# A router's logits and squares moved into TensorE's column groups, its selection written in two halves, its filling products left out

## The chip, the cores and the metric

One core of one Trainium2 chip runs the whole program in one launch. The metric is the device time of the launch in microseconds (us). The engines run their own instruction streams and meet at semaphores: TensorE (PE, with its weight loads as PEld), VectorE (DVE), ScalarE (ACT), GpSimd (POOL), and SyncE (SP), which here issues nearly all DMA transfers, in order.

## What is computed

A two-layer trunk over 256 tokens of width 1024. Layer 0 mixes with two kinds of attention, layer 1 with retention. Behind each mixer stands a mixture of experts with a router of two levels:

```
xt = rmsnorm(x, ln_ffn[layer])
g_logits = xt @ w_rg + b_rg                  # 4 groups
e_all = (xt @ w_re + b_re).reshape(t, 4, 8)  # 32 experts
g_sel = argmax(g_logits);  p_g = softmax(g_logits)[g_sel]
e_logits = e_all[g_sel]                      # the 8 experts of that group
top_p, top_j = top_k(softmax(e_logits), 2)
gate = p_g * top_p / sum(top_p)
out[token] = sum over its 2 experts of gate * (silu(x @ w_gate[e]) * (x @ w_up[e])) @ w_down[e]
x = x + out
```

All data is float32. Each expert has three matrices of 2 MB; with 32 experts and two layers that is 403 MB of weights, read once from device memory.

## The kernel before

**Weights.** A ring of 12 slots of 2 MB in on-chip memory takes the experts' matrices in the order gate, up, down, expert by expert (96 units a layer). SP issues a transfer (line 492) as soon as the slot's earlier unit was used; TensorE counts used units in the semaphore `moe_used`. The first 12 units of a layer are issued during the mixer before it, whenever a slot of the mixer falls free. Unit 12 waits for the first gate product of the layer to be finished.

**Mixer's end.** The output projection leaves the residual, turned (features in partitions, tokens in columns), in four PSUM banks `acc[0..3]`. Its products are done bank after bank (`OUT0:b`).

**Router, before.** `experts(l)` exists once for each engine.
- ACT squares bank b (`sq{b}`, line 1430), DVE multiplies it with the norm's gain into `xnT` (`xn{b}`, line 1797). In layer 1 ACT also copies the banks to `raw` (line 1433), since the banks are needed in untransposed form there.
- POOL adds the four blocks of squares to one (`sum{l}`, lines 625 and 626).
- TensorE makes the logits with the tokens as the stationary operand: for each of 8 blocks of 128 features and each of 2 halves of the tokens a product of 128x128 weights with 36 moving columns (line 955). A float32 product is two instructions in the trace. Ahead of the last 2 blocks (k = 6) it waits for POOL's sum and makes the sums of squares (line 671).
- ACT takes the root (`std`, line 1436), DVE the reciprocal (`rs`, line 1801), and scales the logits with it (line 1806).
- DVE's selection is a chain of small instructions (lines 1816 to 1835) that ends with `asg`, the choice of experts.
- Meanwhile TensorE turns `xnT` back to token rows (`tr`, line 965: 4 banks of 4 transposes), and ACT scales them by the reciprocal into `scaled_rows` (`xs`, line 1442). In layer 1 TensorE also turns `raw` back into `acc` (line 974); SP's 12th unit of that layer waits for this.
- From `asg` TensorE counts tokens for each expert (`ct`, `rk`: 5 products, lines 989 to 993). DVE makes the number of rounds, each token's place, and with `choose(0)` the selection matrix `sel` of the first group (line 1851), then the gates' shares; last it raises `g_copied` and others to 1 (line 1864).
- **Filling products** (`keep_running`, line 981): products whose result nobody reads. In layer 0 alone two of 512 columns stand ahead of the wait for `asg`; in both layers two of 256 columns stand behind the counting products.

**Experts.** For each group and each quad of 4 experts TensorE gathers the tokens (line 1081: `scaled_rows` times `sel`), ACT and DVE copy the result, then come gate and up products in four column groups of 32 (line 1097), the down product likewise (line 1130), and the combination into `acc` (line 1018 or 1025). The first gather of a layer waits for `sel_ready` and for `g_copied`.

Of the kernel before, what the change touches and what calls it, by code (L numbers as in the profile page):

```python
# [29 lines left out]
P = 128  # L30
# [28 lines left out]
for _n, _w in (("ident", 128), ("tri", 128), ("cos", 32), ("sin", 32), ("iota", 32), ("arg4", 4), ("arg8", 8),  # L59
               ("more", ROUNDS - 1), ("pick", 8), ("mla", 384), ("fox", 384)):  # L60
    CONSTS[_n] = (_at, _at + _w)
    _at += _w
# [20 lines left out]
def tables():  # L83
# [26 lines left out]
    put("pick", p[:, None] % 32 == np.arange(HEADS)[None, :])  # L110
# [13 lines left out]
def build(nc, x_in, w_in_e, ln_q_e, w_uq_e, ln_kv_e, w_ukv_e, w_out_e,  # L124
          w_out_o, w_gate, w_up, w_down, ln_f, gains_turned, w_router, b_small, units_o, consts, consts_odd, out):
    ctx = ExitStack()
    with ctx:
# [12 lines left out]
        AT_SMALL = AT_CONST + 384  # L140
        whole = sb("whole", [P, AT_SMALL + 1008])
# [9 lines left out]
        small = at(AT_SMALL, "small", [P, 1008])  # L151
# [61 lines left out]
        sq = at(AT_A + 2048, "squares", [P, 4, 2 * SEQ])  # L213
        rows = at(AT_A, "scaled_rows", [P, TC, DC, P])
# [41 lines left out]
        zlog = cut(16, "p (c h) -> p c h", c=TC)  # L256
        zabs = cut(16, "p (c h) -> p c h", c=TC)
        zexp = cut(16, "p (c h) -> p c h", c=TC)
        logf = cut(16, "p (c h) -> p c h", c=TC)
        cum = cut(16, "p (c h) -> p c h", c=TC)  # L260
# [5 lines left out]
        lg = cut(2 * NR, "p (c n) -> p c n", c=TC)  # L266
# [67 lines left out]
        def norm_steps(e):  # L334
            chunks = range(TC)
            transposed = [f"{e}:xT{i}" for i in range(4)]
            if e in ("ffn0", "ffn1"):
                copies = (lambda b: [f"{e}:raw{b}"]) if e == "ffn1" else (lambda b: [])
                return {"dve": [f"{e}:xn{b}" for b in range(4)] + [f"{e}:rs", f"{e}:lg"],
                        "act": sum([[f"{e}:sq{b}"] + copies(b) for b in range(4)], [])  # L340
                        + [f"{e}:std"] + [f"{e}:xs{n}" for n in range(4)]}
# [18 lines left out]
        router_pe = lambda l: ([f"ss{l}", f"lg{l}"] + [f"tr{l}:{n}" for n in range(4)] + (["raw"] if l else [])  # L360
# [24 lines left out]
        G = Steps([f"n{a}" for a in range(16)] + ["sum0", "gates0", "sum_odd", "sum1", "gates1"])  # L385
# [193 lines left out]
        def _(pool):  # L579
# [52 lines left out]
            sum_squares("ffn1", "sum1", sq)  # L632
# [4 lines left out]
        def _(pe):  # L637
# [307 lines left out]
            def experts(l):  # L945
# [11 lines left out]
                last.then_inc(pe_s, PE.done(f"lg{l}"))  # L957
                row_banks = (2, 3, 1, 2)
                for n in range(4):
                    if n == 2:  # L960
                        pe.wait_ge(act_s, A.at(f"{e_}:std"))
                    if n == 3:
                        pe.wait_ge(act_s, A.at(f"{e_}:xs0"))
# [3 lines left out]
                    last.then_inc(pe_s, PE.done(f"tr{l}:{n}"))  # L967
                if l == 1:
# [10 lines left out]
                def keep_running(bank, n, cols):  # L979
                    for _ in range(n):  # L980
                        nc.tensor.matmul(wk[bank][:, 0:cols], ident, small[:, 0:cols], start=True, stop=True)
# [9 lines left out]
                nc.tensor.matmul(wk[0][:, 0:32], C("tri"), a_[0], start=True, stop=True)  # L991
                nc.tensor.matmul(wk[0][:, 32:64], C("tri"), a_[1], start=True, stop=False)
                nc.tensor.matmul(wk[0][:, 32:64], all_ones, a_[0], start=False, stop=True).then_inc(pe_s, PE.done(f"rk{l}"))
                pe.wait_ge(act_s, A.at(f"{e_}:xs3"))
                keep_running(1, 2, 256)
# [5 lines left out]
                with pe.Fori(0, nr) as r:  # L1001
                    for i in range(GROUPS):
# [67 lines left out]
                        pe.wait_ge(m["sel_ready"], it + 1)  # L1070
                        for e in range(PER):
                            n_ = it * PER + e
                            quad = e // 4
                            if e % 4 == 0:

                                pe.wait_ge(m["g_copied"], it * 2 + (quad + 1))
# [190 lines left out]
        def _(act):  # L1267
# [69 lines left out]
            nc.scalar.activation(pick[:, :], C("pick"), ACT.Copy)  # L1337
# [87 lines left out]
            def experts(l, arrived):  # L1425
                m = M[l]
                e_ = f"ffn{l}"
                for b in range(4):
                    arrived(b)
                    nc.scalar.activation(sq[:, b, :], acc[b], ACT.Square).then_inc(act_s, A.done(f"{e_}:sq{b}"))  # L1430
                    if l == 1:
# [3 lines left out]
                act.wait_ge(pe_s, PE.at(f"ss{l}"))  # L1435
                nc.scalar.activation(std, wk[1][:, 0:2], ACT.Sqrt, scale=1.0 / D, bias=eps[:, 0:1]
                                     ).then_inc(act_s, A.done(f"{e_}:std"))
                act.wait_ge(dve_s, V.at(f"{e_}:rs"))
                for n, bank in enumerate((2, 3, 1, 2)):
# [164 lines left out]
        def _(dve):  # L1604
# [186 lines left out]
            def experts(l):  # L1791
# [3 lines left out]
                for b in range(4):  # L1795
# [3 lines left out]
                       ).then_inc(dve_s, V.done(f"{e_}:xn{b}"))  # L1799
                dve.wait_ge(act_s, A.at(f"{e_}:std"))  # L1800
# [3 lines left out]
                dve.wait_ge(pe_s, PE.at(f"lg{l}"))  # L1804
                for c in range(TC):
                    last = stt(lg[:, c, :], wk[0][:, c * 64:c * 64 + NR], rstd[:, c:c + 1], br[:, l, :],
                               ALU.mult, ALU.add)
# [263 lines left out]
```

## Time and profile before

| | |
|---|---|
| time, median of 3 runs | 1233.09 us (1232.99 to 1234.89) |
| the profiled execution: its time, its span | 1236.42 us, 1234.6 us |
| busy PE, PEld, DVE, ACT, POOL | 942.6, 740.0, 333.7, 278.7, 45.6 us |
| DMA | 456.45 MB, mean 370 GB/s |
| granted TensorE clock, mean | 0.903 of full speed |

Span is the time from the first to the last instruction. A granted clock of 1.00 stands for 2.4 GHz, 0.50 for 1.2 GHz. Busy shares are means over stages with different limits.

### The profile page before, as it was taken

The numbers are of one execution on the slowest core, as the hardware profiler recorded it, in microseconds if no ns is written. First come the engines' busy times: TensorE is split into PE (matmuls) and PEld (weight loads), VectorE is DVE, ScalarE is ACT, GpSimd is POOL, SyncE is SP. The second block draws the span as 40 slices with busy tenths as digits, with TensorE's granted clock in tenths as the row PEclk, the third lists the DMA queues.
The fourth block names the chain that finished last, engine by engine and source line by source line (L and its number), as shares of the span: only waits on it lengthen the run. The fifth ranks groups of instructions, "written<-read, shape, count | busy, mean of one in ns | idle before, by whom it ended". The sixth has DMA issues, their size and how long they took to land.

```text
span 1234.6 us, 29215 instructions
## 1 busy us (share of the span) xinstructions
PE 942.6 (76%) x13270; PEld 740.0 (60%) x13270; DVE 333.7 (27%) x713; ACT 278.7 (23%) x545; POOL 45.6 (4%) x68
## 2 busy tenths in 40 slices
PE   9999878757676665667999999968857565657655
PEld 7878757645455454546898888846635344535443
DVE  3666312101111111113764654312201111111112
ACT  5654411100000000003644445511100000000002
POOL 1043100000000000000100000100000000000000
PEclk9999899878797888879999999989988798978888
DMA  9657799999999999999964534999999999999995
GB/s 329 250 191 287 305 428 425 426 425 426 426 428 424 427 426 425 427 426 423 408 235 151 204 137 150 411 426 427 424 426 426 426 427 427 426 426 427 425 426 229
DMA packets 40381, 456.45 MB, mean 370 GB/s; under 512 B 4784, under 2 KB 5952, under 8 KB 13888
## 3 DMA queue, kind: packets, MB, share of 16 engines
q1 hardware_dynamic: 40032, 454.01, 88.4%
q8 instruction: 105, 1.72, 0.6%
q0 software_dynamic: 224, 0.55, 0.2%
q14 instruction: 20, 0.16, 0.0%
HBM read 453.50 MB, written 1.05 MB: 368 GB/s over the span
## 4 chain that ended last, share of the span: by engine, by line
DMA 45%; PE 43%; another core or an unknown queue 4%; DVE 3%; issue 2%; ACT 1%; POOL 1%; SPq 0%; DVEq 0%; PEldq 0%; ACTq 0%; POOLq 0%
DMA ring<-in_w_gate 19%; DMA ring<-in_w_up 12%; DMA ring<-in_w_down 12%; PE wk L1097 10%; PE wk L1130 4%; PE wk L655 3%; PE wk L659 3%; PE wk L658 3%; DMA ring<-in_units_o 2%; PE wk L1081 2%; PE total L655 2%; PE total L659 2%; PE total L658 2%; PE wk L642 1%
## 5 line engine op out<-in xcount | busy, mean ns | idle before, releaser
L1097 PE MATMUL wk<-ring,xg 128*32 128x128 f32 x8192 | 297.0, 306 | 154.0 <-DMA ring<-in_w_up 69.7
L1097 PEld LDWEIGHTS wk<-ring,xg 128*32 128x32 f32 x8192 | 255.3, 124 | 203.5 <-DMA ring<-in_w_gate 86.8
L1130 PE MATMUL wk<-ring,hidT 128*32 128x256 f32 x2048 | 155.8, 454 | 110.4 <-DMA ring<-in_w_down 78.4
L1130 PEld LDWEIGHTS wk<-ring,hidT 128*32 128x32 f32 x2048 | 71.1, 126 | 179.3 <-issue 156.6
L1892 DVE TENSOR_TENSOR hid<-wk,act_g 128x128 f32<-128x128 f32 x64 | 24.0, 375 | 415.7 <-ACT act_g L1468 415.7
L1468 ACT ACTIVATE act_g<-wk 128x128 f32<-128x128 f32 x64 | 17.8, 278 | 443.6 <-PE wk L1097 443.6
L1482 ACT ACTIVATE ye<-wk 32x256 f32<-32x256 f32 x124 | 46.3, 374 | 275.3 <-PE wk L1130 274.6
L1906 DVE COPY ye<-wk 32x256 f32<-32x256 f32 x124 | 52.6, 424 | 200.4 <-PE wk L1130 199.6
L1643 DVE TENSOR_TENSOR slot_parts<-ring,slot_parts 128x1024 fp32r<-128x1024 f32 (+1 forms) x82 | 98.2, 1246 | 26.3 <-ACT slot_parts L1316 26.1
L1316 ACT ACTIVATE slot_parts<-ring 128x1024 fp32r<-128x1024 f32 (+1 forms) x82 | 83.0, 1070 | 36.0 <-PE wk L655 18.8
L1081 PEld LDWEIGHTS wk<-sel,scaled_rows 128*128 128x128 f32 x512 | 61.9, 200 | 11.7 <-issue 9.4
L1081 PE MATMUL wk<-sel,scaled_rows 128*128 128x128 f32 x512 | 63.7, 285 | 3.9 <-PE wk L1130 2.4
L655 PE MATMUL wk<-slot_parts,x_high 128*128 128x512 f32 x128 | 52.1, 407 | 0.6 <-DVE rotated_b L1948 0.6
L659 PE MATMUL wk<-slot_parts,x_low 128*128 128x512 f32 x128 | 49.9, 390 | 0.0
L658 PE MATMUL wk<-slot_parts,x_high 128*128 128x512 f32 x128 | 49.8, 389 | 0.0
L1018 PE MATMUL total<-gT,ye 128*128 128x256 f32 (+1 forms) x128 | 34.4, 427 | 3.1 <-DVE ye L1906 3.1
L1025 PE MATMUL total<-ye,gT 128*128 128x512 f32 (+1 forms) x64 | 31.9, 641 | 3.2 <-DVE ye L1906 3.2
L1018 PEld LDWEIGHTS total<-gT,ye 128*128 128x128 f32 (+1 forms) x128 | 26.7, 214 | 10.9 <-issue 6.8
L1881 DVE COPY xg<-wk 128x512 f32<-128x512 f32 x16 | 11.1, 692 | 77.7 <-PE wk L1081 77.7
L597 POOL TENSOR_SCALAR xn<-xn,small 128x128 f32<-128x128 f32 (+1 forms) x32 | 24.9, 791 | 82.3 <-DVE small L1738 80.0
L655 PEld LDWEIGHTS wk<-slot_parts,x_high 128*128 128x128 f32 x128 | 24.1, 188 | 6.3 <-issue 1.0
L658 PEld LDWEIGHTS wk<-slot_parts,x_high 128*128 128x128 f32 x128 | 24.1, 188 | 5.5 <-issue 1.0
(306 smaller groups left out, 1164.9 us busy)
## 6 DMA issues: line engine op xcount, KB each, us to landing
ring<-in_w_gate SPq DMA_DIRECT2D x64, 2048.0 KB, 49.5
ring<-in_w_up SPq DMA_DIRECT2D x64, 2048.0 KB, 49.7
ring<-in_w_down SPq DMA_DIRECT2D x62, 2048.0 KB, 50.0
ring<-in_units_o SPq DMA_DIRECT2D x11, 2048.0 KB, 8.8
ring<-in_w_out_o SPq DMA_DIRECT2D x4, 2048.0 KB, 7.6
ring<-in_w_in_e SPq DMA_DIRECT2D x3, 2048.0 KB, 17.1
ring<-in_w_out_e SPq DMA_DIRECT2D x2, 2048.0 KB, 16.8
ring<-in_w_down SPq DMA_DIRECT2D x4, 1024.0 KB, 47.5
```

The lines of the kernel that those rows point to most:

```text
L655: ins = nc.tensor.matmul(dst, sh, mh, start=(k == 0 and first), stop=False, skip_group_check=True)
L658: nc.tensor.matmul(dst, sh, ml, start=False, stop=False, skip_group_check=True)
L659: last = nc.tensor.matmul(dst, sl, mh, start=False, stop=(k == n - 1 and last_one), skip_group_check=True)
L1018: last = nc.tensor.matmul(turned_total[j], ye[rows, j * P:(j + 1) * P], gT[rows, :], start=False, stop=False, skip_group_check=True)
L1025: last = nc.tensor.matmul(acc[2 * c + hf][:, :], gT[rows, tok(c)], ye[rows, hf * 512:(hf + 1) * 512], start=False, stop=False, skip_group_ ...
L1081: last = nc.tensor.matmul(b[:, k * P:(k + 1) * P], rows[:, c, 4 * half + k, :], sel[:, c, 4 * quad:4 * quad + 4, :].rearrange("p e s -> p ...
L1097: last = nc.tensor.matmul(wk[0][32 * j:32 * j + 32, part * P:(part + 1) * P], xe[:, k, :], w_[:, k, j * P:(j + 1) * P], start=(k == 0), st ...
L1130: last = nc.tensor.matmul(wk[3][32 * j:32 * j + 32, 0:256], hidT[:, k, :], wd[:, k, j * 256:(j + 1) * 256], start=(k == 0), stop=(k == 3))
L1316: nc.scalar.activation(part[h_slot][:, cols], ring[u_slot][:, cols], ACT.Copy).then_inc(done, 1)
L1482: last = nc.scalar.activation(ye[q, j * 256:(j + 1) * 256], wk[3][32 * j:32 * j + 32, 0:256], ACT.Copy)
L1643: tt(part[u_slot][:, cols], ring[u_slot][:, cols], part[h_slot][:, cols].bitcast(F32), ALU.subtract).then_inc(done, 1)
L1906: last = nc.vector.tensor_copy(ye[q, j * 256:(j + 1) * 256], wk[3][32 * j:32 * j + 32, 0:256])
```

## The change

- The logits are made the other way round: the router's weights are stationary, 256 tokens move, and the results are partial sums in four column groups. Experts' logits go to PSUM bank `wk[0]`, the groups' logits and the sums of squares (a stationary matrix `row4` with ones in its fifth column) to `wk[1]`: 24 products in place of 16 and 2. Blocks 0 to 3 go to column groups 0 to 3; blocks 4 to 7 go to two column groups for each kind of product.
- DVE and ACT copy both banks to `sums`. Four products with `pick`, a matrix that adds the four partial sums, turn them to token rows in `wk[1]`. Root, reciprocal and scaling come after these.
- POOL's sums of squares for the two routers go.
- The first bank of transposes goes ahead of the `pick` products, the others behind them.
- `keep_running` goes, in both layers.
- `choose` writes `sel` in two halves of 4 experts, each with its own step of `sel_ready`, and TensorE waits for a half at each quad. DVE's own wait is for both.
- Constants grow by 56 columns for each partition, and `lg` shares its place with vectors of layer 0.

```diff
-            sum_squares("ffn0", "sum0", sq)
             gating(0)
...
-                for k in range(DC):
-                    if k == 6:
-                        pe.wait_ge(pool_s, G.at(f"sum{l}"))
-                        sums_of_squares(wk[1], sq).then_inc(pe_s, PE.done(f"ss{l}"))
-                    pe.wait_ge(dve_s, V.at(f"{e_}:xn{k // 2}"))
-                    for c in range(TC):
-                        last = nc.tensor.matmul(wk[0][:, c * 64:c * 64 + NR], xnT[:, k, tok(c)], wr[:, l, k, :],
-                                                start=(k == 0 and c == 0), stop=(k == DC - 1), skip_group_check=True)
...
+                def stream(j, i, weights, moving, last=False):
+                    rows_ = slice(32 * j, 32 * j + weights.shape[-1])
+                    ins = nc.tensor.matmul(wk[i][rows_, 0:SEQ], weights, moving, start=(i, j) not in opened, stop=last,
+                                           skip_group_check=True)
...
+                def squares_of(k, j):
+                    stream(j, 1, C("row4"), sq[:, k // 2, (k % 2) * SEQ:(k % 2 + 1) * SEQ])
+                def experts_of(k, j):
+                    return stream(j, 0, wr[:, l, k, GROUPS:], xnT[:, k, :])
+                def groups_of(k, j):
+                    return stream(j, 1, wr[:, l, k, 0:GROUPS], xnT[:, k, :])
+                for b in range(2):
+                    pe.wait_ge(act_s, A.at(f"{e_}:sq{b}"))
+                    pe.wait_ge(dve_s, V.at(f"{e_}:xn{b}"))
+                for part in (squares_of, experts_of, groups_of):
+                    for k in range(4):
+                        part(k, k)
+                for b in range(2, 4):
+                    pe.wait_ge(act_s, A.at(f"{e_}:sq{b}"))
+                    squares_of(2 * b, 0)
+                    squares_of(2 * b + 1, 1)
+                    pe.wait_ge(dve_s, V.at(f"{e_}:xn{b}"))
+                    experts_of(2 * b, 2)
+                    experts_of(2 * b + 1, 3)
+                    groups_of(2 * b, 0)
+                    last = groups_of(2 * b + 1, 1)
+                last.then_inc(pe_s, PE.done(f"st{l}"))
...
+                turn_rows(0)
+                pe.wait_ge(act_s, A.at(f"{e_}:sums"))
+                pe.wait_ge(dve_s, V.at(f"{e_}:sums"))
+                for c in range(TC):
+                    nc.tensor.matmul(wk[1][:, c * 64:c * 64 + 32], sums[:, 0, tok(c)], C("pick"), start=True, stop=True)
+                    last = nc.tensor.matmul(wk[1][:, c * 64 + 32:c * 64 + 40], sums[:, 1, tok(c)], C("pick")[:, 0:8],
+                                            start=True, stop=True)
+                last.then_inc(pe_s, PE.done(f"lg{l}"))
+                turn_rows(1)
+                turn_rows(2)
+                pe.wait_ge(act_s, A.at(f"{e_}:xs0"))
+                turn_rows(3)
...
-                if l == 0:
-                    pe.wait_ge(dve_s, V.at(f"{e_}:lg"))
-                    keep_running(0, 2, 512)
                 pe.wait_ge(act_s, A.at(f"{e_}:xs1"))
                 pe.wait_ge(dve_s, V.at(f"asg{l}"))
...
                 pe.wait_ge(act_s, A.at(f"{e_}:xs3"))
-                keep_running(1, 2, 256)
...
+                act.wait_ge(pe_s, PE.at(f"st{l}"))
+                nc.scalar.activation(sums[:, 1, :], wk[1][:, 0:SEQ], ACT.Copy).then_inc(act_s, A.done(f"{e_}:sums"))
+                act.wait_ge(pe_s, PE.at(f"lg{l}"))
+                nc.scalar.activation(std, wk[1][:, 0:2 * 64].rearrange("p (c n) -> p c n", c=TC)[:, :, NR], ACT.Sqrt,
+                                     scale=1.0 / D, bias=eps[:, 0:1]).then_inc(act_s, A.done(f"{e_}:std"))
...
+                dve.wait_ge(pe_s, PE.at(f"st{l}"))
+                nc.vector.tensor_copy(sums[:, 0, :], wk[0][:, 0:SEQ]).then_inc(dve_s, V.done(f"{e_}:sums"))
                 dve.wait_ge(act_s, A.at(f"{e_}:std"))
...
+                    for quad in range(2):
+                        for c in range(TC):
+                            e = i * PER + 4 * quad
+                            pl = place[:, c, e:e + 4][:, :, None].broadcast_to([P, 4, SLOTS])
+                            ins = tt(sel[:, c, 4 * quad:4 * quad + 4], pl, slots, ALU.is_equal)
+                        ins.then_inc(m["sel_ready"], 1)
```

## Rows read from the trace of the kernel before

**Rows 1.** The page, span in 40 slices: busy tenths of the DMA engines.

```profile
DMA  9657799999999999999964534999999999999995
```

**Rows 2.** Windows: from:to, length, busy time by engine, PEclk, DMA share, GB/s.

```profile
146.00:152.00 6.00, 6.00 (x134) 5.52 (x136) 1.45 (x3) 1.88 (x2) 0.32 (x1) 1.00 0.32 87
...
156.00:540.00 384.00, 262.98 (x4976) 200.40 (x4972) 55.90 (x141) 33.89 (x94) 0.00 (x0) 0.86 1.01 426
...
800.00:803.00 3.00, 2.19 (x67) 1.80 (x66) 0.40 (x2) 0.28 (x1) 0.00 (x0) 1.00 0.82 273
```

**Rows 3.** Timeline of SP: start, length, issue; the first unit behind each router.

```profile
150.31 0.33 SPq L492 DMA_DIRECT2D ring<-in_w_gate  x1
...
799.73 0.33 SPq L492 DMA_DIRECT2D ring<-in_w_gate  x1
```

**Rows 4.** Chain that ended last, layer 0's router: start, length, work.

```profile
129.30 0.13 PE total L659
...
132.74 0.73 POOL squares L626
...
134.25 1.76 PE wk L955 x8
...
139.47 2.38 PE wk L981 x4
...
144.53 3.84 PE wk L1081 x32
```

**Rows 5.** The same chain, layer 1's router.

```profile
780.37 0.29 issue
...
783.92 0.94 PE wk L955 x8
...
785.41 3.91 ACT scaled_rows L1442 x4
...
789.39 0.38 PE wk L989 x2
...
790.03 0.20 DVE small L1839
...
792.32 5.46 PE wk L1081 x32
```

**Rows 6.** Timeline of DVE: selection's end in layer 0, its ends in layer 1.

```profile
140.43 0.22 DVE L1835 TENSOR_TENSOR asg<-tmp,small 128x64 f32<-128x64 f32 x1
...
785.40 0.16 DVE L1816 TENSOR_REDUCE small<-small 128x2 f32<-128x8 f32 x1
...
789.02 0.23 DVE L1835 TENSOR_TENSOR asg<-tmp,small 128x64 f32<-128x64 f32 x1
```

**Rows 7.** Timeline of all engines: durations of work like the new work.

```profile
154.16 1.93 PE L1130 MATMUL wk<-ring,hidT 128*32 128x256 f32 x32 [1.38 <-DVE hidT L1895]
...
783.96 0.26 ACT L1436 ACTIVATE small<-wk,small 128x2 f32<-128x2 f32 x1 [1.61 <-PE wk L671]
784.25 0.17 DVE L1801 RECIPROCAL small<-small 128x2 f32<-128x2 f32 x1 [2.53 <-ACT small L1436]
...
784.95 0.42 DVE L1806 SCALAR_TENSOR_TENSOR small<-wk,small 128x36 f32<-128x36 f32 x2 [0.53 <-PE wk L955]
...
803.21 0.39 DVE L1899 COPY gT<-wk 128x256 f32<-128x256 f32 x1
```

**Rows 8.** Windows around both routers; the third number from the end is the clock.

```profile
132.00:133.50 1.50, 0.02 (x1) 0.00 (x0) 0.00 (x0) 0.00 (x0) 1.38 (x2) 1.00 1.04 404
134.00:140.50 6.50, 6.50 (x28) 5.94 (x28) 3.95 (x23) 3.75 (x5) 0.00 (x0) 0.50 1.02 427
...
785.50:789.50 4.00, 3.19 (x29) 2.74 (x27) 3.33 (x20) 3.98 (x5) 0.00 (x0) 1.00 1.01 432
789.50:792.50 3.00, 2.29 (x15) 1.84 (x16) 2.12 (x11) 2.97 (x8) 0.06 (x1) 1.00 1.03 431
792.70:796.00 3.30, 3.30 (x17) 3.30 (x17) 0.76 (x2) 1.52 (x3) 1.24 (x5) 0.50 0.99 422
```

More of the change, by code:

```diff
@@ L59 @@
 for _n, _w in (("ident", 128), ("tri", 128), ("cos", 32), ("sin", 32), ("iota", 32), ("arg4", 4), ("arg8", 8),
-               ("more", ROUNDS - 1), ("pick", 8), ("mla", 384), ("fox", 384)):
+               ("more", ROUNDS - 1), ("pick", 32), ("row4", 32), ("mla", 384), ("fox", 384)):
     CONSTS[_n] = (_at, _at + _w)
@@ L213, in build @@
         sq = at(AT_A + 2048, "squares", [P, 4, 2 * SEQ])
+        sums = at(AT_A, "router_sums", [P, 2, SEQ])
         rows = at(AT_A, "scaled_rows", [P, TC, DC, P])
@@ L255, in build @@
         share2 = cut(TC * GROUPS, "p (c g) -> p c g", c=TC)
[L256 to L260, printed above, removed]
+        forget = cut(80)
+        zlog, zabs, zexp, logf, cum = (forget[:, 16 * i:16 * i + 16].rearrange("p (c h) -> p c h", c=TC) for i in range(5))
+        lg = forget[:, 0:2 * NR].rearrange("p (c n) -> p c n", c=TC)
         mx = cut(2 * DEEP, "p (b c) -> p b c", b=DEEP)
@@ L338, in norm_steps @@
                 copies = (lambda b: [f"{e}:raw{b}"]) if e == "ffn1" else (lambda b: [])
-                return {"dve": [f"{e}:xn{b}" for b in range(4)] + [f"{e}:rs", f"{e}:lg"],
+                return {"dve": [f"{e}:xn{b}" for b in range(4)] + [f"{e}:sums", f"{e}:rs", f"{e}:lg"],
                         "act": sum([[f"{e}:sq{b}"] + copies(b) for b in range(4)], [])
-                        + [f"{e}:std"] + [f"{e}:xs{n}" for n in range(4)]}
+                        + [f"{e}:sums", f"{e}:std"] + [f"{e}:xs{n}" for n in range(4)]}
             act = sum([[f"{e}:sa{c}", f"{e}:std{c}"] for c in chunks], [])
@@ L359, in build @@
         att_pe += ["O7"]
-        router_pe = lambda l: ([f"ss{l}", f"lg{l}"] + [f"tr{l}:{n}" for n in range(4)] + (["raw"] if l else [])
+        router_pe = lambda l: ([f"st{l}", f"tr{l}:0", f"lg{l}", f"tr{l}:1", f"tr{l}:2", f"tr{l}:3"] + (["raw"] if l else [])
                                + [f"ct{l}", f"rk{l}"])
@@ L384, in build @@
                   + N["ffn1"]["dve"] + router_dve(1) + N["fin"]["dve"])
-        G = Steps([f"n{a}" for a in range(16)] + ["sum0", "gates0", "sum_odd", "sum1", "gates1"])
+        G = Steps([f"n{a}" for a in range(16)] + ["gates0", "sum_odd", "gates1"])
         def wide(s):
@@ L957, in experts @@
[L957 to L963, printed above, removed]
+                opened = set()
+                def stream(j, i, weights, moving, last=False):
+                    rows_ = slice(32 * j, 32 * j + weights.shape[-1])
+                    ins = nc.tensor.matmul(wk[i][rows_, 0:SEQ], weights, moving, start=(i, j) not in opened, stop=last,
+                                           skip_group_check=True)
+                    opened.add((i, j))
+                    return ins
@@ L1336, in _ @@
             act.wait_ge(const_in, 16)
-            nc.scalar.activation(pick[:, :], C("pick"), ACT.Copy)
+            nc.scalar.activation(pick[:, :], C("pick")[:, 0:HEADS], ACT.Copy)
             link(nc.scalar.activation(nc_parts[:, :], const[:, 0:SEQ], ACT.Copy, scale=0.0))
@@ L1434, in experts @@
                                              ).then_inc(act_s, A.done(f"{e_}:raw{b}"))
-                act.wait_ge(pe_s, PE.at(f"ss{l}"))
-                nc.scalar.activation(std, wk[1][:, 0:2], ACT.Sqrt, scale=1.0 / D, bias=eps[:, 0:1]
-                                     ).then_inc(act_s, A.done(f"{e_}:std"))
+                act.wait_ge(pe_s, PE.at(f"st{l}"))
[3 more added lines that the diff above has]
+                                     scale=1.0 / D, bias=eps[:, 0:1]).then_inc(act_s, A.done(f"{e_}:std"))
                 act.wait_ge(dve_s, V.at(f"{e_}:rs"))
-                for n, bank in enumerate((2, 3, 1, 2)):
+                for n, bank in enumerate((2, 3, 0, 2)):
                     c, half = n // 2, n % 2
```

43 lines of the change are left out of this document (18 added, 25 removed).

## Prediction

> **What bounds the kernel now.** I read the page first. Its row of DMA slices [rows 1] is full in two long stretches, the experts of the two layers, and the windows say at what rate: 426 GB/s from 156 to 540 us [rows 2]. In these stretches the weight stream sets the time, so the order of work between two experts is worth nothing there. What can be gained or lost lies at each stretch's beginning. The 12 units issued ahead are all the ring holds; when they have landed, the stream stands still until the first gate product of the layer frees a slot. So I looked for the moment the stream runs dry. In layer 0 the window from 146 to 152 us moved 87 GB/s in place of 426: 6 x (1 - 87/426) = 4.8 us are lost, and the next unit is issued at 150.31 [rows 2, 3]. In layer 1 the window from 800 to 803 moved 273 GB/s: 3 x (1 - 273/426) = 1.1 us lost, next issue at 799.73 [rows 2, 3]. Hence the rule for the sum: a router that frees its first slot earlier gains one for one, up to 4.8 us in layer 0 and 1.1 us in layer 1; one that frees it later loses one for one. All behind it is shifted: the later stages start from the last units of the stream.
>
> Then the chain that ended last, for what lies between the mixer's last product and the first gather. Layer 0: last product ends at 129.43, POOL's sum of squares ends at 133.47, the last logits end at 136.01, the first filling products run from 139.47 to 141.85, the gather starts at 144.53 [rows 4]: 15.10 us from mixer to gather. Layer 1: the last product ends at 780.37, the logits at 784.86, the gather starts at 792.32 [rows 5]: 11.95 us. The reader should see that POOL's sum is a step of the chain in layer 0 and none in layer 1, where TensorE goes from the logits' first products to their last without a pause.
>
> Last the clock. In layer 0 TensorE stood idle from 132.0 to 133.5, waiting for POOL, and then ran at 1.2 GHz from 134 to 140.5 [rows 8]. After long work there, the filling products included, it was back at 2.4 GHz and the gather took 3.84 us [rows 4]. In layer 1 the clock stayed at 2.4 GHz until 792.5 and fell to 1.2 for 792.7 to 796, in the gather, which took 5.46 us [rows 5, 8]: 1.62 us more than in layer 0.
>
> **The change, part by part.** The new path from the mixer's last product to the gather, at 2.4 GHz:
> - *Streams.* Four column groups of 256 moving columns: 16 products of that shape (32 instructions) took 1.93 us [rows 7], 0.48 for a round of four. Blocks 0 to 3 are three rounds. For each of the last two banks, squares and experts fill one round and groups another: four more. 7 x 0.48 = 3.38 us. Lower bound: 24 products packed without a hole, 6 rounds, 2.90. Upper bound: in the last two banks only pairs run together, 9 rounds, 4.34. I take 3.38, since products of this shape do overlap. Squares and `xnT` of the last bank are ready before their turn: ACT and DVE work bank by bank while the streams run.
> - *Copies to `sums`*, DVE and ACT side by side: 0.39, as a DVE copy of this shape took [rows 7], and 0.04 for the hand-over; ACT's should be like it. 0.43. The first four transposes cover this.
> - *`pick` products*: 8 instructions with 128x128 weights and few columns, like the last 8 of the logits: 0.94 [rows 5].
> - *Root, reciprocal, scaling.* Before, root and reciprocal lay beside the logits; now they follow them. Root to reciprocal 784.25 - 783.96 = 0.29 and 0.04 to start, reciprocal with its own wait 0.2, scaling to selection 785.40 - 784.95 = 0.45 [rows 6, 7]: 0.98.
> - *Selection* 785.40 to 789.25: 3.85 [rows 6]. *Counting* until DVE reads it, 790.03 - 789.25: 0.78. *From there to the gather*, 792.32 - 790.03: 2.29 [rows 5, 6].
> - *`choose` in halves*: two more DVE instructions ahead of the gather. They carry the same elements, so the bounds are 0 and 2 x 0.22, a small DVE instruction [rows 6]; I take 0.10. Nothing is gained by the first half being ready: the first gather also waits for `g_copied`, which DVE raises after both halves and the shares. Later groups' halves are made inside the stream-bound stretch; that stretch hides them (without it, 0.10 a group).
>
> Sum: 3.38 + 0.43 + 0.94 + 0.98 + 3.85 + 0.78 + 2.29 + 0.10 = 12.75 us, 12.80 with a hand-over at the start. Layer 0: 129.43 + 12.80 = 142.23, **2.30 earlier** than 144.53. The filling products' part in that: before, the counting products waited for them from 140.65 (end of `asg` [rows 6]) to 141.85. Layer 1 keeps its 0.29 of issue [rows 5]: 780.66 + 12.80 = 793.46, **1.14 later** than 792.32. There nothing waited for POOL, and the two-step sum with the root behind it is longer.
>
> What the path pays for an idle TensorE. In layer 0 the last transposes wait for ACT's first row copy (3.91/4 = 0.98 [rows 5]) after the reciprocal, so they end near 136.3; `asg` comes near 139.1. That is 2.8 us without a product, then five small ones, then 2 us of nothing. Before, 1.5 us of idling were followed by 1.2 GHz. So:
> - *The gather of layer 0 at 1.2 GHz for a part*: between 0 and, all of it at 1.2, 3.84 x (1.76/0.94 - 1) = 3.35; the ratio is that of the same 8 logits instructions at the two clocks [rows 4, 5]. I take layer 1's 1.62, a gather after such a pause.
> - *Counting products of layer 0*, ten instructions with few columns: at the pace of the same 8 logits instructions, 10/8 x (1.76 - 0.94) = 1.03 more at 1.2 GHz, and 0 at 2.4. I take 1.03, since the pause ahead of them, 2.8 us, is nearest to the 1.5 us that the low clock followed.
> - *Layer 1*: the gather was at 1.2 GHz already with its two filling products, so I take no difference. Bounds: back to 3.84 (-1.62) or all at 1.2 (7.19 - 5.46 = +1.73).
>
> Off the path: POOL's freed time is idle time. SP's 12th unit of layer 1 is issued some 0.5 us later, with about 10 us of stream still queued, so it costs nothing; ACT's row copies and table loads end before DVE needs them. The 56 columns of constants are 28.7 KB at the head of SP's queue: 0.07 us at 426 GB/s, or 0 where the start's filler hides it; I take 0.1 with the rounding.
>
> Layer 0: -2.30 + 1.62 + 1.03 = +0.35. Layer 1: +1.14. Start: +0.1. Together **+1.6 us**. The profiled execution's 1236.42 becomes 1238.0; it lies 3.3 above the median, so the median of 1233.09 becomes **1234.7**.
>
> **The rivals.**
> 1. *The clock is low longer* (slower). At 1.2 GHz through one whole gather (+1.73) and also for the counting products of layer 1 (+1.03): 1.6 + 2.8 = +4.4, 1237.5. It decides from 0.9 us more than my sum. For it: TensorE has less to do than in either router before. Against it: layer 1 held 2.4 GHz from 785.5 to 789.5 [rows 8], when it had little but transposes, which the change keeps. The Trainium skill (TensorE: Matmul & The Clock Gate, section Part 4: PE-mode transpose) says that transposes do not count as busy in the way that products do and do not bring the full clock. By that rule layer 1's clock would be low from the counting on and the time would be this rival's; the trace's 1.00 in that window does not bear the rule out, so I leave it the chance of a quarter together with the rest of this rival.
> 2. *Pairs of column groups don't overlap in the last two banks*: 9 rounds, +0.97 a layer, 1.6 + 1.9 = +3.5, 1236.6. Against it: the four groups did overlap in every down product.
> 3. *The clock holds* (faster): both gathers take 3.84 and counting runs at 2.4 GHz: -2.30 + 1.14 - 1.62 + 0.1 = -2.7, 1230.4. For it: the streams keep TensorE dense to 132.8, where POOL's wait broke it before. Against it: the pause after that is longer.
> 4. *The path of layer 1 is hidden by the stream*: that would need units still in flight at 800; the window of 273 GB/s says there were none. It would give 1.6 - 1.1 = +0.5, and is inside my own case.
>
> **How the numbers follow.** A measurement of this kernel can tell 0.2% from no change, 2.5 us. My case 0.54 (its own range 1232.7 to 1235.6), rival 1 0.23, rival 2 0.08, rival 3 and what I didn't see on that side 0.15. Faster 0.15, same 0.56, slower 0.29: rivals 1 and 2 fall just beyond the upper bound but for a small part. The range goes from near rival 3 to just past rival 1: 1230.8 to 1237.8.
>
> **What would show it.** Right: streams done 3.4 us after the mixer, gather of layer 0 starting at 142 to 143.5 and of layer 1 near 793.5 (relative to the mixer's end, 13 us each), a low clock in both gathers, the first issue behind each router near the old one in layer 0, one us later in layer 1, and the dry spells of the stream changed by just that. Wrong: a gather of layer 0 at 2.4 GHz, or streams of 4.3 us, or a counting step that is late in layer 1.

## The result and the profile after

| | before | changed |
|---|---|---|
| median of 5 runs | 1233.56 us (1232.99 to 1234.89) | 1238.62 us (1236.97 to 1239.97) |
| ratio, 95% interval | | 1.0035 (1.0024 to 1.0047) |
| the profiled execution: its time, its span | 1236.42, 1234.6 us | 1239.97, 1237.9 us |

The change made the kernel slower, by 5.1 us in the medians and by 0.35%, 4.3 us (3.0 to 5.8), in the ratio, which is not the quotient of the two medians. The median lies 0.8 us over the upper end of the range.

The page's row of DMA slices stayed full in the same two stretches, compare [rows 1]:

```profile
DMA  9547799999999999999963534999999999999995
```

The windows at the beginnings of the two stretches, to be read beside [rows 2], and the first issue behind each router (timeline of SP), beside [rows 3]:

```profile
146.00:153.00 7.00, 7.00 (x120) 6.52 (x122) 1.10 (x3) 1.88 (x2) 0.00 (x0) 0.84 0.38 129
157.00:540.00 383.00, 261.93 (x4956) 197.70 (x4949) 56.29 (x146) 33.62 (x93) 0.00 (x0) 0.87 1.01 426
800.00:806.00 6.00, 5.77 (x143) 5.01 (x142) 0.69 (x1) 0.94 (x2) 0.00 (x0) 0.98 0.54 172
```
```profile
151.71 0.33 SPq L491 DMA_DIRECT2D ring<-in_w_gate  x1
...
803.30 0.33 SPq L491 DMA_DIRECT2D ring<-in_w_gate  x1
```

The first unit of layer 0 is issued 1.40 us later than before (151.71 against 150.31), the first of layer 1 3.57 us later (803.30 against 799.73). In layer 1 the dry spell grew from 1.1 to 6 x (1 - 172/426) = 3.6 us. The 3.57 hold the 1.40 of layer 0. Between and behind these two points nothing changed by more than 0.3 us. From layer 0's first issue to the end of layer 1's mixer it was 780.37 - 150.31 = 630.06 us before and is 781.71 - 151.71 = 630.00; from layer 1's first issue to the end of the span it was 434.9 and is 434.6. So the whole difference of the two spans, 3.3 us, was made in the two routers and the first gathers: from the mixer's end to the first issue layer 0 took 1.05 us longer and layer 1 2.24. What a router does to the time can therefore be read from four numbers: how long after its mixer each layer's gather starts, and how long that gather takes. They don't give the whole time: in the 16 profiles below, the span less the two times to the first issue lies between 1192.4 and 1194.8 us, and that spread of 2.4 us comes from elsewhere.

The chain that ended last, layer 0's router, beside [rows 4]:

```profile
129.66 0.12 PE total L656
...
129.84 3.22 PE wk L951 x48
...
134.74 0.27 ACT small L1463
...
139.30 0.23 DVE asg L1863
...
139.67 0.60 PE wk L1015 x2
...
142.28 0.90 DVE sel L1881 x4
...
143.81 5.95 PE wk L1106 x32
```

And layer 1's, beside [rows 5]:

```profile
781.71 0.40 issue
782.11 3.22 PE wk L951 x48
785.33 0.59 PE wk L985 x4
785.93 0.38 PE wk L993 x2
...
787.00 0.27 ACT small L1463
...
787.95 0.16 DVE small L1844
...
791.56 0.23 DVE asg L1863
...
792.58 0.20 DVE small L1867
...
793.54 0.90 DVE sel L1881 x4
...
795.08 6.27 PE wk L1106 x32
```

The reader should see three things. The streams (line 951) took 3.22 us, near the 3.38 worked out for them. The counting products (line 1015) took 0.60 us for the first two instructions in layer 0, where the old kernel took 0.38 in layer 1. And both gathers are long: 5.95 and 6.27 us, where before they took 3.84 and 5.46 [rows 4, 5]. The clock in the windows around them, beside [rows 8]:

```profile
130.00:137.50 7.50, 6.26 (x72) 4.32 (x64) 3.77 (x18) 3.33 (x6) 0.00 (x0) 1.00 0.99 370
138.50:148.00 9.50, 6.50 (x30) 6.43 (x30) 4.00 (x19) 5.69 (x12) 1.44 (x6) 0.50 0.95 404
...
785.00:793.00 8.00, 6.33 (x54) 5.43 (x50) 4.83 (x26) 6.12 (x11) 0.00 (x0) 1.00 1.01 428
793.50:800.00 6.50, 4.92 (x23) 4.95 (x24) 2.20 (x11) 3.76 (x5) 1.45 (x6) 0.50 1.02 436
```

In layer 0 TensorE held 2.4 GHz through streams, summing products and transposes, and ran at 1.2 GHz from 138.5 to 148: counting products and most of the gather. In layer 1 the low stretch is 793.5 to 800, and of TensorE's work it takes in most of the gather alone.

### The profile page after: what moved, and what is told of

The parts are those of the page before. It is cut to its first block, busy times and chain, and to the rows that moved or that the text cites. A ratio compares the mean times of both kernels' runs of the same rounds, so it can differ in the third digit from the quotient of the medians.

```text
span 1237.9 us, 29293 instructions
## 1 busy us (share of the span) xinstructions
PE 943.1 (76%) x13298; PEld 738.9 (60%) x13298; DVE 335.9 (27%) x735; ACT 279.6 (23%) x547; POOL 36.5 (3%) x60
## 3 DMA queue, kind: packets, MB, share of 16 engines
HBM read 453.53 MB, written 1.05 MB: 367 GB/s over the span
## 4 chain that ended last, share of the span: by engine, by line
PE 45%; DMA 41%; another core or an unknown queue 6%; DVE 4%; issue 2%; ACT 1%; POOL 0%; DVEq 0%; PEldq 0%; ACTq 0%; POOLq 0%
DMA ring<-in_w_gate 15%; DMA ring<-in_w_up 12%; DMA ring<-in_w_down 12%; PE wk L1122 11%; PE wk L1155 6%; PE wk L652 3%; PE wk L656 3%; PE wk L655 3%; DMA ring<-in_units_o 2%; PE wk L1106 2%; PE total L652 2%; PE total L656 2%; PE total L655 2%; PE wk L639 1%
## 5 line engine op out<-in xcount | busy, mean ns | idle before, releaser
L1122 PE MATMUL wk<-ring,xg 128*32 128x128 f32 x8192 | 302.7, 309 | 149.4 <-DMA ring<-in_w_up 74.4
L1122 PEld LDWEIGHTS wk<-ring,xg 128*32 128x32 f32 x8192 | 260.2, 124 | 201.1 <-DMA ring<-in_w_up 85.6
L1106 PEld LDWEIGHTS wk<-sel,scaled_rows 128*128 128x128 f32 x512 | 64.4, 207 | 13.3 <-issue 9.3
L1043 PE MATMUL total<-gT,ye 128*128 128x256 f32 (+1 forms) x128 | 31.6, 401 | 3.1 <-DVE ye L1936 3.1
L652 PE MATMUL wk<-x_high,slot_parts 128*128 128x256 f32 x96 | 27.4, 285 | 0.0
```

The source lines that it names most:

```text
L652: ins = nc.tensor.matmul(dst, sh, mh, start=(k == 0 and first), stop=False, skip_group_check=True)
L1043: last = nc.tensor.matmul(turned_total[j], ye[rows, j * P:(j + 1) * P], gT[rows, :], start=False, stop=False, skip_group_check=True)
L1106: last = nc.tensor.matmul(b[:, k * P:(k + 1) * P], rows[:, c, 4 * half + k, :], sel[:, c, 4 * quad:4 * quad + 4, :].rearrange("p e s -> p ...
L1122: last = nc.tensor.matmul(wk[0][32 * j:32 * j + 32, part * P:(part + 1) * P], xe[:, k, :], w_[:, k, j * P:(j + 1) * P], start=(k == 0), st ...
```

## The experiments

Two theories were put against each other. The clock theory: the loss comes from running counting products and gathers at 1.2 GHz, since the filling products are gone. The path theory: it comes from the longer sequence of copy, summing product, root and scaling.

All kernels ran beside the kernel before on the same chip, but not all on one chip, so that versions from different rounds are compared by their ratios rather than by their medians. Medians are of 7 to 12 runs (5 in the first and third row), ratios are to the kernel before with their 95% intervals. In the table, "to gather" is the start of the first gather less the end of the mixer's last product, and "to issue" the same for the first weight unit, both from the one profiled execution of each kernel. The time of that execution stands beside the median, since it can lie up to 3 us from it.

| version | median us | profiled us | ratio | layer 0: to gather, gather, to issue | layer 1: to gather, gather, to issue |
|---|---|---|---|---|---|
| before, first profile | 1233.56 | 1236.42 | | 15.10, 3.84, 20.88 | 11.94, 5.46, 19.35 |
| before, second profile | | 1234.53 | | 14.56, 3.84, 20.34 | 12.34, 3.84, 18.12 |
| changed | 1238.62 | 1239.97 | 1.0035 (1.0024 to 1.0047) | 14.03, 5.95, 21.93 | 13.37, 6.27, 21.59 |
| changed, filling put back | 1233.21 | 1232.38 | 1.0001 (0.9989 to 1.0013) | 13.02, 3.81, 18.78 | 13.36, 3.81, 19.12 |
| the same, second time | 1233.64 | 1232.69 | 1.0001 (0.9989 to 1.0013) | 13.03, 3.81, 18.78 | 13.36, 3.81, 19.11 |
| before, no filling | 1236.00 | 1236.68 | 1.0018 (1.0009 to 1.0027) | 14.56, 6.66, 23.16 | 11.93, 5.47, 19.34 |
| changed, selection whole | 1238.22 | 1239.20 | 1.0034 (1.0022 to 1.0046) | 13.81, 6.48, 22.23 | 13.17, 6.67, 21.78 |
| filling in layer 0 alone | 1235.44 | 1235.15 | 1.0017 (1.0008 to 1.0025) | 13.03, 5.43, 20.41 | 13.36, 3.81, 19.11 |
| filling in layer 1 alone | 1236.18 | 1237.71 | 1.0023 (1.0013 to 1.0034) | 14.03, 6.48, 22.45 | 13.41, 3.81, 19.16 |
| filling by transposes | 1233.18 | 1233.22 | 0.9994 (0.9985 to 1.0003) | 13.04, 3.81, 18.79 | 13.37, 3.81, 19.13 |
| new in 0, old in 1 | 1234.37 | 1232.82 | 0.9996 (0.9987 to 1.0005) | 13.02, 3.81, 18.77 | 12.64, 3.81, 18.39 |
| old in 0, new in 1 | 1235.73 | 1234.31 | 1.0019 (1.0008 to 1.0030) | 13.87, 3.81, 19.62 | 13.36, 3.81, 19.11 |
| new in 0, old in 1, 4 of 512 | 1235.17 | 1233.34 | 1.0008 (0.9999 to 1.0017) | 13.63, 3.81, 19.38 | 12.15, 3.81, 17.91 |
| new in 0, old in 1, 3 of 256 | 1233.86 | 1235.06 | 0.9999 (0.9989 to 1.0009) | 13.04, 3.81, 18.79 | 14.28, 3.81, 20.03 |
| old in both, 3 of 256 | 1233.65 | 1233.65 | 0.9996 (0.9987 to 1.0005) | 14.81, 3.81, 20.57 | 12.56, 3.81, 18.31 |
| transposes, selection whole | 1233.80 | 1234.15 | 0.9994 (0.9985 to 1.0002) | 12.79, 3.84, 18.57 | 13.14, 3.84, 18.92 |

**The filling products put back into the changed kernel.** They go to other banks than before, since the counting products now lie in `wk[1]`.

```diff
+                def keep_running(bank, n, cols):
+                    for _ in range(n):
+                        nc.tensor.matmul(wk[bank][:, 0:cols], ident, small[:, 0:cols], start=True, stop=True)
+                if l == 0:
+                    pe.wait_ge(dve_s, V.at(f"{e_}:lg"))
+                    keep_running(1, 2, 512)
                 pe.wait_ge(act_s, A.at(f"{e_}:xs1"))
...
                 pe.wait_ge(act_s, A.at(f"{e_}:xs3"))
+                keep_running(0, 2, 256)
```

> The changed kernel with the filling products of before put back, as many as before (layer 0: two of 512 columns ahead of the wait for the choice of experts; both layers: two of 256 columns behind the counting products). Clock theory (the change loses because TensorE runs at 1.2 GHz in the gathers and counting products): most of layer 0's loss comes back, the gather of layer 0 near 3.84 us in place of 5.95, counting products at 2.4 GHz, the first weight unit of layer 0 issued near 149 us in place of 151.7; total 2 to 3.5 us under the changed kernel, at 1235 to 1236.5. Path theory (it loses because the new sequence of copy, summing product, root and scaling is longer): no more than 0.5 us under the changed kernel, 1238 or more.

It took 1233.21 us, 5.0 us under the changed kernel with the whole selection, which ran on the same chip in the same rounds (1238.22); by the ratios, 1.0001 against 1.0034, it is 4.1 us. That is more than the clock theory asked for, and the path theory is out: path and halves are still in this version. Timeline of TensorE, layer 0, then the window around it:

```profile
136.08 1.88 PE L1014 MATMUL wk<-small,const 128*128 128x512 f32 x4
138.84 0.38 PE L1022 MATMUL wk<-asg,small 128*128 128x32 f32 x2 [0.88 <-DVE asg L1871]
...
139.95 1.11 PE L1014 MATMUL wk<-small,const 128*128 128x256 f32 x4
141.98 3.81 PE L1114 MATMUL wk<-sel,scaled_rows 128*128 128x128 f32 x32 [0.92 <-DVEq L1902]
```
```profile
137.00:142.00 5.00, 3.19 (x18) 1.97 (x16) 3.74 (x21) 4.94 (x12) 0.00 (x0) 1.00 0.99 424
```

With the filling products (line 1014) in the two waits the clock stays at 2.4 GHz, the counting products start with 0.38 in place of 0.60, and the gather takes 3.81. The first unit goes out 18.78 us behind the mixer in place of 21.93. A second run, beside the last version below, was to be 0.5 us over that version; it gave the same ratio as the first, 1.0001, and no difference among the three.

> The changed kernel with the filling products put back, a second time, beside the best version on the same chip. Theory: 0.5 us over the best version, 0.3 to 0.8 us under the kernel before. Rival: no difference among the three.

**The kernel before without its filling products.** Both `keep_running` calls and the wait ahead of the first are taken out of it.

> The kernel before without its filling products, all else as it was. Clock theory: the gather of layer 0 at 1.2 GHz for a part or all of it (5.5 to 7.2 us in place of 3.84), less the 1.2 us that the counting products waited for the filling ones; layer 1's gather low as well, in executions where it was at 2.4 GHz; 1 to 3.5 us over the kernel before, 1234.5 to 1237. Path theory: the filling products held up the counting products, so without them it is up to 1 us under the kernel before.

It lost 0.18%, 2.2 us. The counting products no longer waited 1.2 us behind `asg`, but the gather of layer 0 ran nearly whole at 1.2 GHz (timeline of TensorE, then window):

```profile
143.50 6.66 PE L1077 MATMUL wk<-sel,scaled_rows 128*128 128x128 f32 x32 [1.64 <-DVEq L1860]
```
```profile
143.00:149.00 6.00, 5.50 (x26) 5.51 (x27) 1.24 (x6) 4.09 (x5) 1.45 (x6) 0.50 0.65 279
```

So by the ratios the filling products are worth 2.2 us with the old router and 4.1 us with the new one (5.0 by the medians). Without them TensorE stood idle for 2.60 us ahead of layer 0's counting products with the new router and for 1.33 us with the old one; that this is why they are worth more is likely, but not shown.

**The selection matrix made whole.** The diff's part in `choose` and the two waits on `sel_ready` are undone, the rest of the change stays.

> The changed kernel with the selection matrix made whole again (two instructions of 256 elements in place of four of 128, one step of the semaphore). Both theories: 0.1 to 0.3 us under the changed kernel, since DVE took 0.90 us for the four in place of 0.76 ahead of each first gather; not to be told from it by the time, only by the row. A third theory, that the halves or their waits cost inside the experts' loop too: 1 us or more under it.

The row shows 0.2 us a layer (to gather 13.81 against 14.03, 13.17 against 13.37), the time shows nothing: 1.0034 against 1.0035. The halves aren't the loss, and no gain from them is to be seen.

**The kernel before, a second profile.**

> The kernel before, unchanged, for a second profile. Its profiled execution took 1236.42 us, 3 us over its median; if layer 1's gather at 1.2 GHz (5.46 us) belonged to that execution and not to the kernel, this one shows a gather near 3.84 us in layer 1 and a span near 1231.5 to 1233; if it belongs to the kernel, 5 to 6 us again.

Its layer 1 (timeline of TensorE):

```profile
792.87 3.84 PE L1081 MATMUL wk<-sel,scaled_rows 128*128 128x128 f32 x32 [0.70 <-DVEq L1864]
```

The 5.46 us of [rows 5] belonged to that one execution. With a gather of 3.84 the span is 1232.7, and 5.2 us lie between it and the changed kernel's 1237.9. That this is nearly the difference of the medians is in part luck: both executions lie about 1 us over their medians. The clock fell in this execution too, but earlier, while TensorE worked on transposes (lines 965 and 974), and the gather still started 12.34 us behind the mixer (timeline of TensorE, windows):

```profile
784.83 3.38 PE L965 MATMUL wk<-const,xnT 128*128 128x128 f32 x16
788.00 2.19 PE L974 MATMUL total<-const,residual_turned 128*128 128x128 f32 x16
```
```profile
785.20:788.50 3.30, 3.30 (x18) 3.30 (x17) 2.96 (x19) 2.75 (x3) 0.00 (x0) 0.50 1.00 427
788.60:790.00 1.40, 1.40 (x15) 1.40 (x14) 0.69 (x4) 1.38 (x3) 0.00 (x0) 1.00 1.06 456
```

**Filling in one layer alone.** From here on the versions share one source, in which each layer can have either router, and filling products by number: `PRE` of 512 columns ahead of the wait for `asg`, `POST` of 256 columns behind the counting products. All keep the selection in halves unless said.

```diff
+OLD = []            # layers with the router of before
+PRE = {0: 2}        # filling in layer 0 alone; the other version: PRE = {}, POST = {1: 2}
+POST = {0: 2}
```

> The new router in both layers, filling products in layer 0 alone (two of 512 and two of 256 columns), none in layer 1. Theory (each layer's gather pays for itself; layer 1 lost 2.5 us of the 5 by its clock): gather of layer 0 near 3.84 us, of layer 1 near 6.3; 2 to 2.5 us over the kernel with filling in both layers, at 1235.3 to 1235.8. Rival (layer 1's clock falls with or without its filling products, as in the first profile of the kernel before): the same as with filling in both, 1233.2 to 1233.8.

> The new router in both layers, filling products in layer 1 alone (two of 256 columns). Theory (the two layers' losses add up, 3.1 us of them in layer 0 by the profiles): 2.7 to 3.2 us over the version with filling in both, near 1236.2; gather of layer 0 at 5.4 to 6.7 us. Rival (layer 0's filling does little, the loss is layer 1's): within 1 us of the version with filling in both.

The medians are 2.2 us (no filling in layer 1) and 3.0 us (none in layer 0) over the version with both, and add up to about 5; by the ratios it is 2.0 and 2.7 us, together 4.7 against the 4.1 of both. That is what was expected of the times. What was expected of the first version's gathers did not come: its profiled execution had them the other way round, 5.43 in the filled layer and 3.81 in the unfilled one (timeline of TensorE):

```profile
143.01 5.43 PE L1146 MATMUL wk<-sel,scaled_rows 128*128 128x128 f32 x32 [0.93 <-DVEq L1944]
...
793.50 3.81 PE L1146 MATMUL wk<-sel,scaled_rows 128*128 128x128 f32 x32 [1.87 <-DVEq L1944]
```

That execution took 1235.15 us, near its version's median, so no row shows that the 2 us of this version are lost in layer 1's gather. All 16 profiles together say more: of the first gathers with filling ahead of them 2 of 24 were slow (5.43 and 5.46 us), of those without 7 of 8 (5.47 to 6.67). The filling makes the low clock in the gather rarer, it doesn't rule it out. The second version's profile agrees with its median: counting products and gather of layer 0 are slow.

```profile
139.52 0.60 PE L1054 MATMUL wk<-asg,small 128*128 128x32 f32 x2 [2.61 <-DVE asg L1913]
...
143.66 6.48 PE L1146 MATMUL wk<-sel,scaled_rows 128*128 128x128 f32 x32 [1.83 <-DVEq L1944]
```

**Filling by transposes.** The products of the filling are replaced by transposes of one 128x128 block, 16 for two of 512 columns and 8 for two of 256, in about the same TensorE time.

```diff
-                        nc.tensor.matmul(wk[bank][:, 0:cols], ident, small[:, 0:cols], start=True, stop=True)
+                        for i in range(cols // 64):
+                            nc.tensor.transpose(wk[bank][:, (i % 4) * P:(i % 4 + 1) * P], small[:, 0:P], ident)
```

> The new router in both layers with its waits filled as in the version with the filling products put back, but by transposes of 128x128 (16 in place of two products of 512 columns, 8 in place of two of 256, about the same time on TensorE). If any work on TensorE holds the clock: as with the products, near 1233.2 us, both gathers near 3.8 us in most executions. If the rule of the Trainium skill holds that transposes do not count as busy as products do: as without filling, 1237 to 1238.5 us, the gather of layer 0 at 5.4 to 6.7 us.

1233.18 us, not to be told from the filling by products (ratio 0.9994 against 1.0001). Timeline of TensorE and window, layer 0:

```profile
136.97 1.91 PE L1046 MATMUL wk<-const,small 128*128 128x128 f32 x16
...
140.85 1.07 PE L1046 MATMUL wk<-const,small 128*128 128x128 f32 x8
142.89 3.81 PE L1147 MATMUL wk<-sel,scaled_rows 128*128 128x128 f32 x32 [0.97 <-DVEq L1945]
```
```profile
137.00:142.00 5.00, 4.06 (x36) 3.61 (x34) 3.77 (x22) 4.95 (x11) 0.00 (x0) 1.00 1.00 428
```

The filling by transposes kept the clock at 1.00 as the products do. The Trainium skill (TensorE: Matmul & The Clock Gate, section Part 4: PE-mode transpose) says that the full clock does not engage for transposes, as they do not count as busy in the same way. These float32 transposes don't bear that out, here or in the second profile of the kernel before: there the clock also rose, from 0.50 to 1.00, while TensorE had nothing but transposes (785.2 to 790.0).

**The two routers mixed.** New in layer 0 and old in layer 1 (`OLD = [1]`), the reverse (`OLD = [0]`), both with `PRE = {0: 2}`, `POST = {0: 2, 1: 2}`.

> The new router in layer 0 and the router of before in layer 1, both with the filling products of before. Theory (POOL's sum was on the path in layer 0 alone, and with the clock held the new router is worth 2.3 us there and costs 1.1 to 1.4 us in layer 1): about 2.3 us under the kernel before, near 1231.5; first weight unit of layer 0 issued near 147.7 as with the filling put back, gather of layer 1 12 us behind the mixer. Rival (the new router gains nothing even with the clock held, and the median with the filling put back was equal to the one before for that reason): the same as the kernel before, within 0.7 us.

> The other way round: the router of before in layer 0, the new one in layer 1, both with the filling products of before. Theory: 1.1 to 1.4 us over the kernel before, near 1235, the gather of layer 1 starting 13.3 us behind the mixer's last product in place of 12. Rival: the same as the kernel before, within 0.7 us.

The first failed its expectation: 0.9996 in place of some 0.998; its rival, the same as before within 0.7 us, is what came. The second lost as expected: 1.0019 is 2.3 us (1.0 to 3.7), and the gather of layer 1 started 13.36 us behind the mixer. The rows say why so little is left. The new router's path is the same in all profiles with the clock held, the selection in halves and no more filling than before: 13.02 to 13.04 us to the gather in layer 0, 13.36 to 13.41 in layer 1. The old one's is not. In layer 0 it was 15.10, 14.56, 14.81 and here 13.87 us: here the low clock began only at 135 us, so that the last logits and the first filling products were faster than in [rows 4] (chain that ended last):

```profile
134.68 1.24 PE wk L963 x8
...
139.03 1.72 PE wk L1045 x4
```

So what the new router saves on the way to layer 0's gather is between 0.9 and 2.1 us, by the execution.

**More filling.** New in 0 and old in 1 with `PRE = {0: 4}`; the same with `PRE = {0: 2}`, `POST = {0: 3, 1: 3}`; and the old router in both with the latter.

> As the version with the new router in layer 0 and the old one in layer 1, with four filling products of 512 columns in place of two in layer 0, in a wait of some 2 us ahead of the choice of experts. Theory: two were enough, so the same median within 0.5 us, perhaps with fewer late executions. Rival: with two the clock still falls in part of the executions; then the median is 0.5 to 1 us lower.

> The new router in layer 0, the old one in layer 1, with three filling products of 256 columns in place of two behind the counting products in both layers (they end before the gather can start). Theory (what is left between this version and the sum of its parts is that the clock still falls in some executions): 0.5 to 1.5 us under the kernel before, 1232.5 to 1233.5. Rival (two were as good, the rest of the spread has other sources): the same as with two, 1233.6 to 1234.4.

> The router of before in both layers with three filling products of 256 columns in place of two behind the counting products. Theory (layer 1's gather falls to 1.2 GHz in part of the executions of the kernel before, at 1.6 us each): 0.3 to 0.8 us under the kernel before. Rival (the fall in the first profile was one execution in many): the same as the kernel before.

None is told from the kernel before, so the gains that were expected of the last two didn't show. Four products of 512 columns are too many: they end behind `asg`, and the gather starts at 13.63 in place of 13.02. The version with three of 256 shows what the old router can lose in layer 1 (timeline of TensorE, window):

```profile
781.74 1.90 PE L963 MATMUL wk<-small,xnT 128*128 128x36 f32 x8
783.44 3.79 PE L973 MATMUL wk<-const,xnT 128*128 128x128 f32 x16
...
792.31 3.81 PE L1146 MATMUL wk<-sel,scaled_rows 128*128 128x128 f32 x32 [0.50 <-DVEq L1944]
```
```profile
781.50:787.50 6.00, 6.00 (x29) 5.73 (x30) 3.55 (x21) 2.85 (x4) 0.00 (x0) 0.50 1.01 429
```

The clock fell among its logits, and the gather started 14.28 us behind the mixer in place of 11.9 to 12.6.

**The version that the others point to.** New router in both layers, filling by transposes (16 in layer 0, 12 behind the counting products in both), selection whole.

> The new router in both layers, its waits filled by transposes (16 ahead of the choice of experts in layer 0, 12 behind the counting products in both layers), the selection matrix whole. Theory (with the clock held the new router is worth 0.8 to 2 us in layer 0 and costs about 1 in layer 1, and the halves cost 0.15 to 0.2 us a layer): 0.3 to 0.5 us under the version with transposes and halves, near 1232.8, 1 us under the kernel before. Rival (what is gained lies within the spread of the clock, nothing is left to gain): the same as the kernel before, within 0.5 us.

The rows are the best of the new router (12.79 and 13.14 us to the gather, 0.23 to 0.25 us a layer from the selection), but the old router's gather of layer 1 started earlier, after 11.9 to 12.6 us in most profiles. The time is 0.9994 (0.9985 to 1.0002), the ratio that the transposes with halves had: no difference that these runs can tell, as the rival had it. So no version here beats the kernel before by more than the measurement is uncertain.

## Why the prediction was wrong

The step that failed is the one on the clock, in two sizes; the mechanism was named, as part of the sum and as the first rival. Between the two profiled executions the span grew by 3.3 us where the sum had 1.6: layer 1's gather makes 0.8 of the difference (6.27 for 5.46), layer 0's 0.5 (5.95 for 5.46), and the paths to the gathers 0.5. The medians lie further apart, 5.1 us; the 1.6 us that the profiled execution before lost in layer 1's gather, and that this kernel does not usually lose, are about as much. The prediction let that gather stay slow and still took all of the 3.3 us between the profiled execution and the median off the changed kernel's time.

- *Layer 1's gather* ("at 1.2 GHz already with its two filling products, so I take no difference"): mis-sized by about 2.4 us against a gather of 3.84. With the old router and its filling the gather took 3.81 to 3.84 us in five of six profiles; 5.46 was one execution. In the changed kernel it took 6.27, with the selection whole 6.67, and 3.81 in the one profile with filling in layer 0 alone. The profiled execution was taken for the usual one, although it lay 3.3 us over the median, and a late gather was a place where that time could lie.
- *Layer 0's gather* (1.62 taken, bounds 0 and 3.35): 5.95 - 3.84 = 2.11 in the changed kernel's profile, 2.6 in two other profiles of the new router without filling in layer 0 (6.48). The nearest row was a gather of which the low clock covered 3.3 us (792.7 to 796); here the clock was low from 138.5 to 148 and the gather ran from 143.81 to 149.76. Why the low stretch was longer is not shown.
- *Counting products in layer 0* (1.03): right. To the gather it is 14.03 with the low clock and 13.02 without.
- *The new path* (12.80 us): right within 0.25. Measured from layer 1's rows above: streams 3.22 for 3.38, so the pairs of column groups do overlap and rival 2 is out; from there to the summing products 0.60 for 0.43, since the chain goes through the four transposes, 0.59 (the copies ended at about the same time); summing products 1.05 for 0.94; root to scaling 0.97 for 0.98; selection 3.84; counting 0.79; the rest 2.50 for 2.39, of it 0.90 for `choose` in halves. The sum is 12.97.
- *Layer 0's gain* (2.30): 2.08 against the profile it was worked out from, but that execution's old path was the longest of four; against the others it is 0.85 to 1.8.
- *Layer 1's loss* (1.14): 13.36 against 11.9 to 12.6 with the old router, so 0.7 to 1.4 us; against the one execution with 14.28 it is a gain.
- *Start* (0.1): not to be seen; the mixer of layer 0 ended between 128.9 and 130.2 us in the 16 profiles, in no order with the constants' size.
- *Rival 1* (1237.5) is what happened, by a slightly different route: layer 1's counting products stayed at 2.4 GHz, and both gathers were low for a large part. *Rival 3* (the clock holds, 1230.4) didn't happen; with the clock held by filling, the time is that of the kernel before, and not lower. *Rival 4* was dismissed by a wrong reading: 273 GB/s from 800 to 803 says that the stream was still moving there. Its conclusion held all the same: the stream was dry for 1.1 us there, and for 3.6 when layer 1's first issue came 2.24 us later behind the mixer.

What stays open: with the filling of before and fast gathers, the two times to the first issue add up to 37.9 us with the new router and to 38.5 in the second profile of the kernel before, and the ratios don't show these 0.6 us beyond their uncertainty of 1.1 us and more. The other parts of the span, which vary by 2.4 us, are as large again. And the per-layer loss in layer 1 rests on a ratio; the one profile of that version lost its time in layer 0.

## What to carry to other kernels

Where a weight stream hides the rest, the path to the first freed buffer is the place to look, and there a product that does nothing can be worth more than a shorter sequence. Before filling is removed, list every wait of TensorE that it covers and price the work behind each wait at 1.2 GHz, not only the wait. And take the usual execution from the median and two or three profiles: a price read from one execution may be that of a low clock in it.

## What was not expected

- The same kernel, launched again, ran its first gather of layer 1 in 5.46 and in 3.84 us; where the clock falls shifts from launch to launch (792.7 to 796 and 785.2 to 788.5), and the two spans are 1.9 us apart.
- Float32 transposes kept the full clock (1.00 from 137 to 142 us, with 24 transposes and the ten counting instructions). The old router's products of 36 moving columns didn't always: in four of its seven passages through layer 1 the clock fell 3.1 to 4.6 us behind the mixer's last product, among these products or the transposes behind them, though TensorE was at work but for one break of 0.3 us (0.50 from 781.5 to 787.5 in one of them). In layer 0, where it also waits for POOL, it fell in all five. In the new router's 20 passages, with 256 moving columns, the clock never fell before the last transposes were done.
- With that the new router is steadier than the old: with filling as before or by as many transposes, the selection in halves and a fast gather it took 18.77 to 18.79 us to the first issue of layer 0 in five profiles (20.41 in a sixth, whose gather was slow), where the old one took 19.62 to 20.88 in four.
